# Regrouping TensorE's projection work and reordering VectorE and ScalarE around it in a one-core encoder block

### What does this kernel compute?

```python
h = rmsnorm(x, norm_w)
proj = jnp.einsum('bsd,de->bse', h, w_in)            # split in 10 parts
y_a = gated_deltanet(qkv, z, b, a, ...)              # 8 heads of 64, chunks of 64
y_b = forgetting_attention(q, k, v, z, f, ...)       # 8 heads of 64, causal softmax
g_a, g_b = sigmoid(gate_logit + gate_b)
merged = g_a * (y_a @ w_up_gdn) + g_b * (y_b @ w_up_fox)
out = rmsnorm(x + merged @ w_out, final_norm_w)

def step(state, xs):                                 # the recurrence over 16 chunks
    u = w_c - kc_c @ state
    o = qg_c @ state + a_c @ u
    state = state * gl_c + kt_c.T @ u
```

### What does the change do?

TensorE's list loses one group boundary in each of the first four steps of a pair: the `fill(1)` and `fill(3)` become one `fill(4)` at the step's end, `max_scores(5 + 2v)` comes right after the values, and pieces 8 and 10 move from the start of the next step to before that `fill(4)`. The order in which PSUM slots are used stays. `square_sums` of the pair before comes ahead of piece 7. VectorE's `row_max` calls follow the same order; `plus` moves ahead of other steps, the splits of weights come before `gated`, and at s = 0 `gated` moves ahead of `spread_max`. On ScalarE `squares` of the next pair's heads comes ahead of `sigmoid`, and one exponential of the z gate moves behind the next step's `weights`. On VectorE `add_squares` comes ahead of `normalise` at v = 8.

In the recurrence VectorE's `o_scale` leaves the tiles t = 1 and t = 4 (it is made up in t = 2, and after the second chunk of t = 4), and the one large `o_gate` of four tiles is spread over t = 5 to 7. Ahead of it two `scale_q` move one tile later, and the two transfers they need move behind the store of the inverse.

```diff
-        Q_AT = {KQ_AT + 4: (0, 1), KQ_AT + 5: (2, 3), KQ_AT + 6: (4, 5), KQ_AT + 7: (6,), KQ_AT + 8: (7,)}
+        Q_AT = {KQ_AT + 4: (0, 1), KQ_AT + 5: (2, 3), KQ_AT + 7: (4, 5), KQ_AT + 8: (6, 7)}
...
                     load_tile(24 + t // 2)
-                    load_er(t)
-                    load_er(t + 1)
+                    if t + 2 < NT:
+                        load_er(t)
+                        load_er(t + 1)
                 load_tile(28)
...
                 sp.dma_start(tt_dram[:, :, :], tm).then_inc(tt_stored, 16)
+                load_er(NT - 2)
+                load_er(NT - 1)
                 sp.wait_ge(tt_stored, 16)
...
+                SCALE_AT = {2: (0, 1), 3: (2,), 5: (4,), 6: (5,), 7: (6,)}
+                GATE_FIRST = {5: (0, 1), 6: (3, 4), 7: (6, 6)}
+                GATE_SECOND = {5: (2, 2), 6: (5, 5)}
...
-                    if t:
-                        o_scale(t - 1)
+                    for x in SCALE_AT.get(t, ()):
+                        o_scale(x)
+                    if t in GATE_FIRST:
+                        o_gate(*GATE_FIRST[t])
                     chunk(t, 1)
...
                     if t == PAIRS:
-                        o_gate(0, t - 1)
-                    elif t > PAIRS:
-                        o_gate(t - 1, t - 1)
+                        o_scale(t - 1)
+                    if t in GATE_SECOND:
+                        o_gate(*GATE_SECOND[t])
...
+                        if v == 3:
+                            act.wait_ge(z_act, 3 * p + 2)
+                            nc.scalar.activation(fv, fv, ACT.Exp, scale=-1.0).then_inc(z_act, 1)
...
+                    if g < STEPS and v == 4 and p + 1 < PAIRS:
+                        squares(p + 1, 0, fq, q_loaded)
+                        squares(p + 1, 1, fk, k_loaded)
                     for u in gates_through(g - 1):
                         if u >= 2:
                             sigmoid(u, gate[:, :])
...
                         low_part(p, 1)
+                        gated_steps(g)
                         spread_max(p, 0)
+                        plus_steps(g)
                         gate_steps(g)
                     elif v < 4:
-                        row_max(p, 4 + 2 * v)
+                        if v < 2:
+                            row_max(p, 4 + 2 * v)
+                        if v < 3:
+                            plus_steps(g)
                         if v > 1:
                             add_weights(p, v - 1)
                         row_max(p, 5 + 2 * v)
+                        if v == 3:
+                            plus_steps(g)
+                        if v == 2:
+                            dve.wait_ge(z_act, 3 * p + 1)
+                            nc.vector.tensor_scalar(fv, fv, LN_MAX, 1.0, ALU.min, ALU.add).then_inc(z_step, 1)
+                        if v in (1, 2):
+                            row_max(p, 6 + 2 * v)
...
                         gate_steps(g)
+                        gated_steps(g)
...
                         if v == 8:
+                            add_squares(2 * p)
+                            out_gate(p, 0)
                             if p + 1 < PAIRS:
                                 normalise(p + 1, 0)
-                            add_squares(2 * p)
-                            out_gate(p, 0)
...
                     for v in range(4):
-                        max_scores(p, 4 + 2 * v)
+                        if v < 2:
+                            max_scores(p, 4 + 2 * v)
                         key_scores(p, v)
                         past_only(p, v)
                         if v == 0:
                             turn_values(p, 1)
                         else:
                             values(p, v - 1)
-                        fill(1)
-                        max_scores(p, 5 + 2 * v)
                         if v == 1 and p:
                             square_sums(p - 1, 1)
-                        fill(3)
+                        max_scores(p, 5 + 2 * v)
+                        if v in (1, 2):
+                            max_scores(p, 6 + 2 * v)
+                        fill(4)
```

More of the change, by code:

```diff
@@ L1759, in _ @@
                             nc.scalar.activation(fv, fv, ACT.Ln).then_inc(z_act, 1)
-                            act.wait_ge(z_act, 3 * p + 2)
-                            nc.scalar.activation(fv, fv, ACT.Exp, scale=-1.0).then_inc(z_act, 1)
-                        if v == 4 and p + 1 < PAIRS:
-                            squares(p + 1, 0, fq, q_loaded)
-                            squares(p + 1, 1, fk, k_loaded)
                         if v == 5:
@@ L1991, in gate_steps @@
                 def gate_steps(g):
-                    for u in gates_through(g - 1):
-                        if u >= 2:
-                            plus(u, gate[:, :])
                     for t in tiles_split(g):
@@ L1999, in gate_steps, with plus_steps, gated_steps @@
                         split_up_lo(t + 2)
+                def plus_steps(g):
+                    for u in gates_through(g - 1):
+                        if u >= 2:
+                            plus(u, gate[:, :])
+                def gated_steps(g):
                     for u in units_through(g - 1):
@@ L2035, in _ @@
                             add_squares(2 * p - 1)
-                        if v == 2:
-                            dve.wait_ge(z_act, 3 * p + 1)
-                            nc.vector.tensor_scalar(fv, fv, LN_MAX, 1.0, ALU.min, ALU.add).then_inc(z_step, 1)
                         gate_steps(g)
+                        gated_steps(g)
                         if v == 3:
```

### What does the profiler show before the change?

One profiled execution on the slowest core, in us unless ns is written; L12 is line 12 of the kernel. 1 busy time (PEld: TensorE's weight loads), 2 busy tenths in 40 slices (PEclk: granted clock), 3 DMA queues, 4 the chain that ended last, 5 costly groups with the idle time before them and its releaser, 6 DMA issues.

```text
span 952.8 us, 15910 instructions
## 1 busy us (share of the span) xinstructions
PE 926.9 (97%) x6380; PEld 699.5 (73%) x6380; DVE 611.3 (64%) x981; ACT 471.5 (49%) x842; POOL 19.7 (2%) x28
## 2 busy tenths in 40 slices
PE   5999999999999999999999999999999999999997
PEld 4778787888788876666765665666667888888885
DVE  7487668799999934464486786777863534246252
ACT  7555654532866625532647547466454543334131
POOL 1000002020000000000000000000000000000000
PEclk9999999999999999999999999999999999999999
DMA  7111451249223383322553326234125322223162
GB/s 251 43 48 45 102 170 47 68 170 205 91 89 112 108 255 93 101 73 94 131 183 101 100 100 166 89 99 134 35 67 159 105 91 76 68 111 111 39 195 76
DMA packets 115744, 104.87 MB, mean 110 GB/s; under 512 B 34192, under 2 KB 95760, under 8 KB 115288
## 3 DMA queue, kind: packets, MB, share of 16 engines
q1 hardware_dynamic: 104008, 80.27, 30.7%
q10 hardware_dynamic: 10512, 19.40, 5.5%
q0 software_dynamic: 1152, 4.19, 1.5%
HBM read 76.84 MB, written 27.00 MB: 109 GB/s over the span
## 4 chain that ended last, share of the span: by engine, by line
PE 47%; ACT 1%; DVE 1%; DMA 1%; issue 1%; SPq 0%; DVEq 0%; ACTq 0%
PE pj L2153 6%; PE pj L2155 6%; PE pj L2154 6%; PE pc L2286 3%; PE pa L2252 3%; PE pa L2221 2%; PE pj L2164 1%; PE pj L2166 1%; PE pj L2165 1%; PE pb L2312 1%; PE pb L2301 1%; PE pc L2419 1%; PE pc L2417 1%; PE pb L2419 1%; PE pb L2417 1%; PE pa L2419 1%
## 5 line engine op out<-in xcount | busy, mean ns | idle before, releaser
L144 PE MATMUL pj<-h_hi,w_hi 128*128 128x512 f32 x504 | 203.6, 404 | 0.5 <-DVE w_lo L132 0.5
L145 PE MATMUL pj<-h_lo,w_hi 128*128 128x512 f32 x504 | 196.9, 391 | 0.0
L146 PE MATMUL pj<-h_hi,w_lo 128*128 128x512 f32 x504 | 196.5, 390 | 0.0
L144 PEld LDWEIGHTS pj<-h_hi,w_hi 128*128 128x128 f32 x504 | 94.5, 188 | 23.9 <-issue 1.1
L146 PEld LDWEIGHTS pj<-h_hi,w_lo 128*128 128x128 f32 x504 | 94.6, 188 | 20.4
L145 PEld LDWEIGHTS pj<-h_lo,w_hi 128*128 128x128 f32 x504 | 94.7, 188 | 17.9 <-issue 0.2
L2153 PE MATMUL pj<-h_hi,w_hi 128*128 128x512 f32 x248 | 103.0, 415 | 0.3 <-PEq L315 0.3
L2155 PE MATMUL pj<-h_hi,w_lo 128*128 128x512 f32 x248 | 96.9, 391 | 0.0
L2154 PE MATMUL pj<-h_lo,w_hi 128*128 128x512 f32 x248 | 96.8, 390 | 0.0
L2153 PEld LDWEIGHTS pj<-h_hi,w_hi 128*128 128x128 f32 x248 | 46.5, 188 | 23.5 <-issue 14.5
L569 ACT ACTIVATE xc<-pj 128x512 f32<-128x512 f32 x39 | 23.3, 597 | 72.5 <-PE pj L146 71.8
(11 more groups left out here) (366 smaller groups left out, 1859.6 us busy)
## 6 DMA issues: line engine op xcount, KB each, us to landing
w_raw<-in_w_in SPq DMA_DIRECT2D x48, 512.0 KB, 4.4
fox_scratch<-xc ACTq DMA_DIRECT2D x39, 256.0 KB, 2.3
qkv<-in_x SPq DMA_DIRECT2D x8, 512.0 KB, 6.5
fa<-rows_scratch POOLq DMA_DIRECT2D x8, 512.0 KB, 5.1
rv<-fr_scratch SPq DMA_DIRECT2D x16, 256.0 KB, 4.2
ma<-m_scratch SPq DMA_DIRECT2D x8, 512.0 KB, 4.1
rv<-in_w_out SPq DMA_DIRECT2D x8, 512.0 KB, 4.5
w_raw<-in_x SPq DMA_DIRECT2D x8, 512.0 KB, 4.5
```

Of the source, the lines that this page charges most:

```text
L144: nc.tensor.matmul(o, w_hi[:, slot, k], h_hi[:, k, cols], start=(k == 0), stop=False)
L145: nc.tensor.matmul(o, w_hi[:, slot, k], h_lo[:, k, cols], start=False, stop=False)
L146: last = nc.tensor.matmul(o, w_lo[:, slot, k], h_hi[:, k, cols], start=False, stop=(k == KT - 1))
```

### How fast was the old version?

| what | value |
|---|---|
| median of 3 runs | 953.27 us (952.41 to 954.54) |
| the profiled execution | 954.61 us, span 952.8 us |
| TensorE matmuls busy | 926.9 us, 97% of the span |
| VectorE, ScalarE busy | 611.3 us (64%), 471.5 us (49%) |
| granted TensorE clock | 1.000 over the span |
| recurrence | about 344 to 454 us |
| attention | about 479 to 732 us, some 62 us a pair |

### Faster or slower?

New time over old: 0.9947, so faster.

| kernel | median | runs | ratio to before, 95% interval |
|---|---|---|---|
| before | 953.27 us | 952.24 to 955.87 | |
| changed | 948.72 us | 947.41 to 949.91 | 0.9947, 0.9933 to 0.9961 |

A forecast was written before the change was run, and what follows sets the result against it. TensorE, busy for 97% of the span, was taken as the bound. Terms -1.5 - 0.6 - 1.2 - 1.1 - 3.4 + 3.6 = -4.2 us took the median from 953.27 to 949.1 us, range 945.6 to 951.7.

The forecast's parts named there:

- recurrence: Recurrence: moving `o_scale` removes TensorE's waits for VectorE's subtraction, 1.2 us at t = 1 and 0.3 at t = 4: -1.5 us.
- inverse and `scale_q`: Before the recurrence: store and reload start 1.3 us sooner, TensorE doesn't wait for them, late rows fit by 0.9: 0.
- squares first: ScalarE, pair 0, v = 4: squares ahead of the sigmoid come 1.3 us earlier, removing the wait of `head_sums`: -0.6 us.
- addition first: VectorE, pair 1, v = 8: adding squares ahead of `normalise`, which waits for a DMA, removes TensorE's wait: -1.2 us.
- `plus` first, piece 7: Pair 2: an earlier `plus` gives an earlier sigmoid and read of piece 6, removing piece 7's wait: -1.1 us.
- merge with its new waits: First four steps of each pair: 16 boundaries less, -3.4 us, against new waits for reads and exponentials, +3.6 us.
- The slower rival: Recurrence's start: late decay rows land 6.2 us late and hold the first chunk, 955.3 us; chance 0.04.
- the merge costs more: Merged steps: new waits of 7.2 us make the sum -0.6, 952.7 us, no measurable change; chance 0.09.
- Piece 5's waits and the late bound: Merged v = 0: piece 5 waits for the read of piece 4, pair 1's key 0 for `spread_max`: 2.7 us.
- Boundaries cost nothing: Fills on TensorE: the 3.4 us for fewer boundaries are not there, sum -0.8, 952.5 us; chance 0.03.
- In full: Merged steps: new waits cost 0.3 us and not 3.6, gain 7.5, 945.8 us; chance 0.17.
- Removed waits come back: `head_sums`, `square_sums`, `through` meet the next late thing; half of 4.4 us is gone: -2.0, 951.3 us; chance 0.04.

The follow-up runs named there:

- more_boundaries: Kernel before with the fill of four at v = 6, 8 and 10 split in two and two around the second `values`, twelve boundaries more: 956.41 us, ratio 1.0038.
- merge_alone: Kernel before with only TensorE's merged fills and the order of VectorE's reads they need, other lists as before: 959.45 us, ratio 1.0064.
- plus_late: Changed kernel with only `plus` put back behind the reads of the maxima at v = 0 to 2: 956.15 us, ratio 1.0029.
- read_first: Changed kernel, v = 0 fills split, `gated` behind `spread_max`, `plus` before `normalise`, and pair 0's piece 6 read before the up weights' split and `gated`: 950.54 us, ratio 0.9971.

### Why the prediction held, and where its steps were wrong

The first number is the forecast's term, the second what the two profiled executions differ by at its place; 0.5 of their 7.2 us lie in small places besides.

| term | forecast | two traces | what the other runs show |
|---|---|---|---|
| recurrence | -1.5 | -1.7 | -0.6 to -1.7; alone -1.2 |
| inverse and `scale_q` | 0 | 0 | -0.6 to -1.4 in five of six; alone -1.1 |
| squares first | -0.6 | -0.2 | the waits moved on |
| addition first | -1.2 | -1.2 | the wait is 1.2, 0, 0, 0 or 2.7 us |
| `plus` first, piece 7 | -1.1 | -1.2 | without it the changed kernel is 7.4 slower |
| merge with its new waits | +0.2 | -0.5 | -0.9 to -1.2 beside split fills |
| not of the change | | -1.9 | weights landing (-1.4), start of attention (-0.5) |

**Recurrence.** The mechanism was right; the size was that of one execution with a long wait.

**Inverse.** This step failed. "TensorE doesn't wait for them now: no gain" was read off the one profile in which a late weight tile held TensorE back. The reload bounds the first `through` in five of the six profiles without the move. What was forecast as 1.3 us of earlier start is 2.7 us of earlier reload (341.12 to 338.44), because the store itself is 1.5 us shorter without the row transfers ahead of it. In the medians this 1 us makes up for the recurrence, which typically gives 1.0 and not 1.5. The slower rival was nearer than its chance said: the rows left 0.44 us and not 0.9.

**Squares first.** `head_sums` came 0.66 us sooner, but ScalarE's list up to `row_norms` was as long as before, and `weight_sums` waits for it. The forecast looked at key 7 alone as what is late next.

**Addition first.** Right; with `normalise` ahead the wait is 1.2 us here, 0 in three profiles and 2.7 in one (in two waits).

**`plus` first.** The size in pair 2 was right and its part was missed. It was priced as a gain of its own, and the merge as +0.2 without it; the merge alone is +6.4. The prediction's rival "the merge costs more" named ScalarE's sigmoid, split and exponential between two `weights`, at twice the new waits: the right mechanism, but for a kernel without `plus` first, where the merge costs 6.4 and not the rival's -3.4 + 7.2 = +3.8. What it lacked is the clock: half of what the two long steps cost comes after the waits, at a granted clock of 0.50. (The one run with a mean clock of 0.999 is 3.5 us above before; no trace of it was kept.)

**Merged fills.** Twelve in a row take 2.95 as forecast (2.94). Piece 5's waits and the late bound were put at 2.7 us less four boundaries of 0.21, +1.86; step v = 0 grew by 1.72. At v = 1 and 2, -1.7 of boundaries and +0.9 of waits, -0.8; the traces say -0.6, with pair 2's wait taken out. Both halves came out smaller. The waits for the exponentials are there, but only about 0.1 us each and too short for the list: piece 8 of pair 0 starts 0.36 us behind piece 7, where it takes 0.22 in the other pairs, and in all four pairs piece 10 starts 0.14 us after the second exponential of key 2 ends. (Five of 0.2 are 1.0, not 0.9, in the forecast's sum.) And a boundary fewer gives less than 0.21 here, since keys 2 and 3 now start right behind a fill: in pair 0 key 2 takes 0.46 us to its last part (496.13 to 496.59), and 0.36 behind a piece in the kernel before (499.20 to 499.56). At v = 3 the forecast had -0.84 and the traces -1.71: the turn's hidden wait for piece 11 was not seen, since the list of waits of before has it as 0.2 us for "issue". This term is the rest of what the merge gave.

**Rivals.** "Boundaries cost nothing" falls by more_boundaries and by the fills' 2.95. "In full" falls by piece 5. "Removed waits come back" holds for `head_sums` alone. So the sum came out within 0.4 us of the median partly by luck, with two errors of about 1 us on one side (inverse, v = 3) and smaller ones on the other (recurrence, squares, additions that often wait for nothing).

### What carries over to other kernels?

A wait that one profile doesn't show can be hidden by an unrelated late transfer upstream: before an edit is priced at nothing, ask how late the engine came to that place. Merging groups on the bound engine saves two or three tenths of a microsecond each at most (here, with what the merge added, some 1 us for sixteen), and takes away cover that engines with in-order lists live on; the moves that let short steps go ahead of long reads are then what the merge stands on, so they are priced with it and not beside it. A wait of 2 us on that engine cost about twice its length here, since its granted clock fell with it. Keep the cover where a read follows at once, and merge where the fill comes to cover one.

### What was not expected of the hardware?

A 2 MB store took 9.0 to 9.7 us from its issue with four 128 KB row transfers issued ahead of it on the queue, and 7.6 to 8.2 us with them behind it; they took 4.2 to 4.4 us ahead of the store and 7.9 to 8.2 behind it. The Trainium skill says that descriptors are consumed in ring order on each DMA engine ("DMA: Bandwidth & Descriptors", Queues, rings and completion order). These times agree with it: what was behind took as much longer as if it waited for most of what was ahead.

A boundary between a fill and the values cost 0.35 us in pair 2 of more_boundaries, against 0.21 between a fill and a piece of maxima: in the step shown 0.25 of 0.40 us fall on the fills and 0.15 on the values. The time alone (0.20 to 0.41 a boundary) doesn't tell the two prices apart.

TensorE's granted clock fell from 1.00 (2.4 GHz) to 0.50 (1.2 GHz) at the end of each of five waits of 2.05 to 2.35 us in merge_alone, plus_late and read_first, or up to 1.3 us behind it, and the fill that followed took 1.2 to 2.5 us longer; behind the waits of 1.5 and 1.2 us in before it stayed at 1.00. In eight of the fourteen profiles it was also 0.50 in a stretch between 15.5 and 19.9 us; an untouched load of rows, issued at 298.4 us in the other six, comes 0.8 to 1.0 us later in these. So much the executions differ by before any of the edits act.
